# Decoder layer on 8 cores: weight loads among the down columns, cached V by position, and an early partial square

## The edit

Three edits. In the feed-forward part the gate weights of the next group's first block are issued ahead of down column block 3 and the up weights ahead of block 5; TensorE waits for the up weights only after its first gate products. Cached V is given as a second input in the order position, request, column; K has a semaphore of its own and V another, which is waited for ahead of the products with it; the second block of z weights is issued behind K and V, and the output copies of the cache behind the first four SSD states. For the norm ahead of cross-attention, ScalarE squares the first 1536 columns of every tile after the third output block, folds their sum into the bias, and squares the other 512 after the fourth. A few semaphores are merged.

```diff
@@ pe_swa_scores
         pe.wait_ge(*at('dve.sw', 'qTs'))
-        pe.wait_ge(*at('kct', 'all'))
+        pe.wait_ge(*at('kct'))
@@ pe_swa_values
+        pe.wait_ge(*at('vct'))
         for g in range(2):
             b = pe_bank(RL, ('dc', g), ('dve.sw', 'dc', g))
@@ pe_ffn
                 pe.wait_ge(*at('wg%d' % (n % 2), n))
-                pe.wait_ge(*at('wu%d' % (n % 2), n))
...
+                        if c2 == 0 and gi == 0:
+                            pe.wait_ge(*at('wu%d' % (n % 2), n))
                         b = pe_bank(ALL, ('fu', n, c2, gi), ('dve.aT', n, c2, gi))
@@ act_norm_a
-        act.activation(out=sqx if tag == 'in' and t < 8 else xn_of(tag, t)[0:rows], in_=src[0:rows], func=AF.Square,
-                       accum_out=nst[0:rows, s4:s4 + 1]).then_inc(*sig('act.sq', tag, t))
+        c0 = 1536 if tag == 'x' else 0
+        act.activation(out=sqx if tag == 'in' and t < 8 else xn_of(tag, t)[0:rows, c0:D], in_=src[0:rows, c0:D], func=AF.Square,
+                       accum_out=nst[0:rows, s4:s4 + 1]).then_inc(*sig('act.std', 'sq', tag, t))
...
-                       bias=eps_t[0:rows]).then_inc(*sig('act.std', tag, t))
+                       bias=nsq[0:rows, t:t + 1] if tag == 'x' else eps_t[0:rows]).then_inc(*sig('act.std', tag, t))
+    def act_xsq(t):
+        rows = trows(t)
+        act.wait_ge(*at('dve.x1', 2, t))
+        act.activation(out=xn1[t % 2][0:rows, 0:1536], in_=resid[0:rows, t, 0:1536], func=AF.Square,
+                       accum_out=nsq[0:rows, t:t + 1]).then_inc(*sig('act.step'))
+        act.wait_ge(*last('act'))
+        act.activation(out=nsq[0:rows, t:t + 1], in_=nsq[0:rows, t:t + 1], func=AF.Identity, scale=1.0 / D,
+                       bias=eps_t[0:rows]).then_inc(*sig('act.step'))
@@ act_program
         act_sample_y()
+        for t in range(9):
+            act_xsq(t)
         for t in T3:
             act_norm('x', t)
@@ pool_front
-        pool.wait_ge(*at('pe.xs', 11))
-        load_w('z1')
@@ pool_qstage
         pool.dma_start(out=kcT, in_=ckt).then_inc(*sig('kct', by=16))
-        pool.dma_start(out=vc_b, in_=cv.rearrange("b j c -> j b c")).then_inc(*sig('kct', 'all', by=16))
+        pool.dma_start(out=vc_b, in_=cvt).then_inc(*sig('vct', by=16))
+        pool.wait_ge(*at('pe.xs', 11))
+        load_w('z1')
@@ pool_program
             for blk in range(nf // 2):
-                if n >= 2:
-                    pool.wait_ge(*at('pe.ffn', 'fu', n - 2, 1, 2))
-                if n >= 1:
+                if n >= 1 and (blk or f0 == 0):
+                    if n >= 2:
+                        pool.wait_ge(*at('pe.ffn', 'fu', n - 2, 1, 2))
                     load_gu(n)
...
             for cb in range(8 if f0 < 36 else 2):
+                if cb in (3, 5) and f0 < 36:
+                    pool.wait_ge(*at('pe.ffn', 'fu', n - 2, 1, 2))
+                    load_gate_up(n, cb == 5)
                 if m >= 2:
                     pool.wait_ge(*at('pe.fd', m - 2, 8))
@@ sp_program
-        sp.dma_start(out=s_k[:, 0:124, :], in_=ck[:, 4:128, :]).then_inc(*sig('kvold', by=16))
-        sp.dma_start(out=s_v[:, 0:124, :], in_=cv[:, 4:128, :]).then_inc(*sig('kvold', by=16))
         sp.wait_ge(*at('pe.q', 0, 7))
         for s in range(NH):
             sp.dma_start(out=h0f[s], in_=sssm[s]).then_inc(*sig('h0f%d' % s, s, by=16))
+        sp.dma_start(out=s_k[:, 0:124, :], in_=ck[:, 4:128, :]).then_inc(*sig('kvold', by=16))
+        sp.dma_start(out=s_v[:, 0:124, :], in_=cv[:, 4:128, :]).then_inc(*sig('kvold', by=16))
@@ make_in_maps
         m['cv'] = f(np.asarray(inp['cache_swa_v'])[0, sb].reshape(NSB, 128, 128))
+        m['cvt'] = f(m['cv'].transpose(1, 0, 2))
```

More of the change, by code:

```diff
@@ L149, in build @@
     ckt = din("ckt", [128, NSB, 128])
+    cvt = din("cvt", [128, NSB, 128])
     cmk = din("cmk", [NSB, 128, 1024])
@@ L211, in build @@
     mhalf = M.put("mhalf", [128, 1], F32)
+    nsq = M.put("nsq", [128, 9], F32)
     W2_AT = M.top
@@ L2029, in pool_rstd @@
         s4 = t % 4
-        pool.wait_ge(*at('act.sq', tag, t))
+        pool.wait_ge(*at('act.std', 'sq', tag, t))
         pool.tensor_scalar(out=nst[0:rows, 4 + s4:5 + s4], in0=nst[0:rows, s4:s4 + 1], scalar1=1.0 / D, scalar2=EPS, op0=ALU.mult,
-                           op1=ALU.add).then_inc(*sig('pool.ms', tag, t))
-        pool.wait_ge(*at('pool.ms', tag, t))
+                           op1=ALU.add).then_inc(*sig('pool.rstd', 'ms', tag, t))
+        pool.wait_ge(*at('pool.rstd', 'ms', tag, t))
         ptt(nst[0:rows, 8 + s4:9 + s4], nst[0:rows, 4 + s4:5 + s4], mhalf[0:rows], ALU.pow, 'pool.rstd', tag, t)
@@ L2104, in pool_front @@
     def pool_front():
-        pool.memset(v_tok[:, :, :, 64:65], 1.0).then_inc(*sig('pool.vones'))
-        pool.memset(mhalf, -0.5).then_inc(*sig('pool.half'))
+        pool.memset(v_tok[:, :, :, 64:65], 1.0).then_inc(*sig('pool.one', 'v'))
+        pool.memset(mhalf, -0.5).then_inc(*sig('pool.one', 'half'))
         for c4 in range(4):
@@ L2119, in pool_front @@
                 if n - 1 == 7:
-                    pool.wait_ge(*at('pool.half'))
+                    pool.wait_ge(*at('pool.one', 'half'))
                 pool_rstd('in', NA[n - 1])
@@ L2185, in load_cm, with load_gate_up @@
         pool.dma_start(out=mvb[s % 4], in_=cmv[s].rearrange("(mt m) c -> m mt c", m=128)).then_inc(*sig('mv%d' % (s % 4), s, by=16))
+    def load_gate_up(n, up):
+        dst, src, nm = (wu, w_up, 'wu') if up else (wg, w_gate, 'wg')
+        for k0 in range(0, NK, 4):
+            pool.dma_start(out=dst[n % 2][:, k0:k0 + 4], in_=src[n, :, k0:k0 + 4]).then_inc(*sig('%s%d' % (nm, n % 2), n, by=16))
     def load_gu(n):
[L2188 to L2191, removed]
+        load_gate_up(n, False)
+        load_gate_up(n, True)
     def pool_program():
```

## The program it belongs to

```python
def layer(x, pos, ssm0, conv0, kbuf, vbuf, mk, mv, lp):
    mix, ... = mixer(rmsnorm(x, lp['norm_mix']), pos, ssm0, conv0, kbuf, vbuf, lp)
    x = x + mix                                               # mix = concat(SSD heads, attention heads) @ w_out
    x = x + cross_attn(rmsnorm(x, lp['norm_x']), mk, mv, lp)  # 4 heads over 256 memory tokens
    x = x + ffn(rmsnorm(x, lp['norm_ffn']), lp)

def swa_cached(q, kcat, vcat, q_pos, k_pos, sinks):           # samples: cached K and V of 128 positions, and the new ones
    s = jnp.einsum('btgrd,bkgd->bgrtk', qg, kcat).astype(jnp.float32) * HEAD_DIM ** -0.5
    p = sink_softmax(s, mask[None, :, None, None] ...)
    o = jnp.einsum('bgrtk,bkgd->btgrd', p.astype(vcat.dtype), vcat)

def ffn(h, lp):                                               # D_FF = 5632
    return (jax.nn.silu(h @ lp['w_gate']) * (h @ lp['w_up'])) @ lp['w_down']

def rmsnorm(x, w):
    y = x * lax.rsqrt(jnp.mean(x * x, axis=-1, keepdims=True) + EPS) * w
```

## Baseline

| | before |
|---|---|
| median of 3 runs | 1999.34 us (1998.25 to 2087.57) |
| the profiled execution: its own time, its span | 2006.7 us, 2005.5 us |
| spans of the eight cores | 1961.6 to 2005.5 us |
| granted TensorE clock, cores | 0.947 to 0.953 |
| busy TensorE / VectorE / ScalarE / GpSimd | 89% / 39% / 27% / 19% |
| chain that ended last: TensorE, VectorE, DMA, issue, ScalarE | 69%, 9%, 7%, 7%, 5% |
| mean DMA rate of the core | 87 GB/s |

### Its profile

One profiled execution on the slowest core, in us unless ns is written; L12 is line 12 of the kernel. 1 busy time (PEld: TensorE's weight loads), 2 busy tenths in 40 slices (PEclk: granted clock), 3 DMA queues, 4 the chain that ended last, 5 costly groups with the idle time before them and its releaser, 6 DMA issues.

```text
span 2005.5 us, 34083 instructions; the slowest of 8 cores (1961.6 to 2005.5 us)
## 1 busy us (share of the span) xinstructions
PE 1775.4 (89%) x12868; PEld 1003.6 (50%) x12868; DVE 783.9 (39%) x1449; ACT 544.1 (27%) x837; POOL 380.7 (19%) x591
## 2 busy tenths in 40 slices
PE   2898896987877799868899998999999999999997
PEld 1454553433333344434444694448744854584464
DVE  2687663557777323328411230113211420140127
ACT  5775451156565204524400000000010000000104
POOL 0211120145565200023111020100210112020100
PEclk9999998888989799888899999999999999999998
DMA  8840537102131966398345155333732356065334
GB/s 221 148 149 7 74 61 108 43 33 85 43 85 51 166 142 136 84 132 132 53 69 85 23 85 93 51 67 51 114 51 56 54 95 106 5 94 93 64 85 179
DMA packets 72414, 173.95 MB, mean 87 GB/s; under 512 B 10528, under 2 KB 19488, under 8 KB 68640
## 3 DMA queue, kind: packets, MB, share of 16 engines
q0 software_dynamic: 55616, 111.24, 35.4%
q1 hardware_dynamic: 15776, 60.40, 9.7%
q10 hardware_dynamic: 864, 0.15, 0.1%
HBM read 263.58 MB, written 21.42 MB: 142 GB/s over the span
## 4 chain that ended last, share of the span: by engine, by line
PE 69%; DVE 9%; DMA 7%; issue 7%; ACT 5%; POOL 1%; DVEq 0%; SPq 0%; ACTq 0%; POOLq 0%
PE ps L485 59%; DMA wu<-w_up 3%; PE ps L632 2%; DVE state L1483 2%; DMA xine<-xpv 2%; PE ps L644 2%; DMA vc_b<-cv 2%; ACT xn L1077 2%; DVE cacc L1553 1%; PE ps L659 1%; DMA wblk<-cmk 1%; DVE rden L1902 1%; PE ps L704 1%; PE ps L705 1%; DVE h0f L1483 1%
## 5 line engine op out<-in xcount | busy, mean ns | idle before, releaser
L485 PE MATMUL ps<-mixT,wg 128*128 128x512 bf16 (+1 forms) x2112 | 354.0, 322 | 18.3 <-DMA wu<-w_up 16.9
L485 PE MATMUL ps<-mixT,wu 128*128 128x512 bf16 (+1 forms) x2112 | 346.0, 317 | 0.0
L1446 ACT ACTIVATE sg<-ps 128x512 f32<-128x512 f32 x132 | 62.4, 473 | 880.2 <-PE ps L485 876.6
L1483 DVE TENSOR_TENSOR aT<-sg,ps 128x512 bf16<-128x512 f32 x132 | 70.1, 532 | 591.0 <-PE ps L485 590.5
L485 PE MATMUL ps<-wd,aT 128*128 128x256 bf16 x2432 | 271.0, 273 | 4.5 <-DVE aT L1483 3.5
L485 PEld LDWEIGHTS ps<-mixT,wg 128*128 128x128 bf16 x2112 | 163.2, 99 | 191.1 <-issue 29.8
L485 PEld LDWEIGHTS ps<-wd,aT 128*128 128x128 bf16 x2432 | 235.6, 98 | 32.1 <-issue 5.3
L485 PEld LDWEIGHTS ps<-mixT,wu 128*128 128x128 bf16 x2112 | 161.3, 98 | 166.1
L1483 DVE TENSOR_TENSOR resid<-resid,ps 128x256 f32<-128x256 f32 (+1 forms) x344 | 157.1, 463 | 176.0 <-PE ps L485 173.5
L485 PE MATMUL ps<-wblk,mixT 128*128 128x512 bf16 (+1 forms) x576 | 128.5, 384 | 1.2 <-ACT mixT L1279 1.2
L1553 DVE SCALAR_TENSOR_TENSOR cacc<-cbuf,cw,cacc 128x512 f32<-128x512 f32 x132 | 98.9, 750 | 51.3 <-ACT cacc L1112 41.7
(11 more groups left out here) (305 smaller groups left out, 2027.3 us busy)
## 6 DMA issues: line engine op xcount, KB each, us to landing
wg<-w_gate POOLq DMA_DIRECT2D x88, 256.0 KB, 7.6
wu<-w_up POOLq DMA_DIRECT2D x88, 256.0 KB, 11.1
wd<-w_down POOLq DMA_DIRECT2D x50, 320.0 KB, 5.8
xin<-xo SPq DMA_DIRECT2D x8, 1024.0 KB, 6.1
h0f<-sssm SPq DMA_DIRECT2D x16, 512.0 KB, 5.3
s_ssm<-h0f SPq DMA_DIRECT2D x16, 512.0 KB, 3.9
wblk<-w_out POOLq DMA_DIRECT2D x16, 512.0 KB, 16.0
xin<-xo SPq DMA_DIRECT2D x32, 256.0 KB, 10.1
```

The source lines that it names most:

```text
L485: i = pe.matmul(out, lhsT=lhs[k], rhs=rhs[k], start=(k == 0), stop=(k == n - 1))
L1446: act.activation(out=sg[k % 2][:, 0:gsz], in_=bank(B.of[('fg', n, c2, gi)])[:, 0:gsz], func=AF.Silu).then_inc(*sig('act.sg', n, c2, gi))
L1483: dve.tensor_tensor(out=out, in0=in0, in1=in1, op=op).then_inc(*sig(*(mark or ('dve.step',))))
```

## Measured

The kernel now needs 1.4% less time.

| | before | after |
|---|---|---|
| median of 4 runs | 1999.08 us | 1970.62 us |
| ratio of after to before, 95% interval | | 0.986 (0.9841 to 0.9879) |
| profiled execution: its own time, its span | 2006.7, 2005.5 us | 1970.1, 1968.9 us |
| spans of the eight cores | 1961.6 to 2005.5 us | 1954.0 to 1968.9 us |
| slowest core | 7 | 0 |

The change made the kernel 28.5 us faster, 1.4%. The cores' spans also came closer together: before they differed by 44 us, after by 15 us.

What follows compares the result with a forecast made beforehand. TensorE, busy 89% of the span, was taken to bound the kernel. Terms 16.9 - 2 + 11.2 + 1 + 5 = 32 us took 1999.3 to about 1967 us, range 1952 to 1984 us.

Steps and rivals of the forecast that it cites:

- Feed-forward: At feed-forward group boundaries, TensorE's four waits for up weights, 16.9 us, all go, with 2 us put back.
- late down blocks: In the feed-forward part, 2 us put back for down weight blocks that come late once gate and up move among them.
- A clock term of 1 us: In the cached attention stretch, granted at a clock of 0.85, 1 us was expected back.
- The down blocks held back by gate and up in the queue: Feed-forward queue: gate and up transfers delay 24 following down blocks by 3 us each, costing 72 us, for about 2035 us.
- Cached K and V: Ahead of the attention scores, TensorE's whole 11.2 us wait for cached V goes, plus 1 us from the clock.
- The early square: Last output block: the shorter ScalarE square wins nothing per tile; the end waits of 3.58 and 2.77 us shrink by about 5 us.

## Review

### Why the prediction was right, and which terms were off

The forecast was 1967 us and the measured time is 1970.6 us, with a gain of 28.5 us where 32 us were summed. The main cause of the gain is that TensorE no longer stands still at the four boundaries from down columns to the next group's gate products. It had waited there for up weights that were issued only after the last down columns. On the slowest core those waits were 16.9 us, the matmuls behind them lost another 8.0 us to the lower clock, and with the loads moved ahead alone the kernel took 0.9882 of its time (23.6 us less). That the sum came within 3.5 us of the gain is partly luck: alone, the feed-forward part gave 3.9 us more than was summed for it, cached K and V gave 4.2 us less, and the two errors cancel.

- **Feed-forward, summed as 16.9 us of waits less 2 us for late down blocks, 14.9 us.** Undersized in the central value. The direction and the small price were right: new waits for down columns are 1.2 to 5.3 us per core. What the term left out is the slow matmuls behind each pause, 8.0 us on that core: 16 matmuls took 5.14 to 6.20 us instead of 3.45 us. The edit alone measured 18.8 us, with an interval of 11.6 to 26.0 us that holds 14.9 us too; but the stage of the slowest core went from 1012 us to 991 us, and the moved loads alone measured 23.6 us (17.6 to 29.6). A clock term of 1 us was in the sum, but for another stretch, the cached attention. The Trainium skill, page TensorE: Matmul & The Clock Gate, section HAM oscillation — how this bites in real kernels, describes the same sequence of a pause for a transfer and slow matmuls behind it, and prices it at half of the time spent at the lower clock. The trace agrees on the sequence; half would be 3.45 us if all 16 matmuls went at 1.2 GHz, and 1.69 to 2.75 us were lost, as the clock rose again among them.
- **The down blocks held back by gate and up in the queue, the strongest way to a slower time, 72 us for 24 blocks.** It did not come. By the edit five blocks follow the gate load in each of four groups, 20 and not 24, which would be 60 us. There are such waits, at most 5.3 us per core in all. A few cost some clock too: after one of 1.92 us on core 0, 64 matmuls of 256 columns took 8.81 us where the block before took 7.15 us.
- **Cached K and V, 11.2 us and 1 us for the clock.** Oversized. The 11.2 us was the wait of core 7 in the profiled execution, and the other seven cores of the same execution waited 3.1 to 10.0 us. That execution took 2006.7 us, 7.6 us above the median. The edit alone measured 8.0 us. The reason as given was right: the scores don't read V. Giving K its own semaphore, with every transfer where it was, measured 8.6 us, although V still took 31.4 us to land. So the new layout and the new order are not what counted. The 1 us for the clock did not come. The 16 query products behind the scores took 4.63 us from start to start behind the 11.2 us wait and take 4.8 us or more now, behind a wait of 1.93 us for ScalarE. From the first query product to the last it was 93.9 us on core 7 before and is 83.3 us on core 0 after, 10.6 us less and so not more than the wait.
- **The early square, 5 us at the end and nothing per tile.** The size came out (5.0 us alone, with an interval of 0.4 to 9.8 us; the stretch is 4.4 us shorter), but by luck, as the split was wrong. ScalarE's 4.64 us per tile and TensorE's 3.62 + 1.05 = 4.67 us looked like a tie, but the modelled durations overlap by some 0.3 us: with the shorter square the tiles went by 4.34 us. Up to the transposes ahead of the last two waits that makes 2.0 us. The two waits shrank from 3.58 and 2.77 us to 2.39 and 2.30 us, 1.7 us and not 5. The remaining 0.8 us is clock: the 16 transposes between these waits took 1.87 us at a granted clock of 0.50 before and take 1.05 us at 1.00 now.
- **One core read for a maximum of eight.** The sum was made on core 7, the slowest. After the change core 0 is the slowest, and it began its query products at 301 us, where core 7 had begun at 297 us before. The difference between these two cores is 36.6 us, more than the medians' 28.5 us. It is 21.0 us in the feed-forward stage, 10.6 us in the query stage, 4.4 us in the last output block, and 4.7 us between that block and the feed-forward stage, less 3.9 us by which core 0 came later to the query stage and 0.2 us elsewhere. The 4.7 us are no term of the change as far as the record shows: core 7 had waited 13.1 us for cached memory keys, the longest of its eight cores, and core 0 waits 8.5 us, while no edit touches that transfer. Each core before had such waits of its own length, so one core's waits are not what the maximum of eight gets back. The 3.5 us missing from the 32 us are within the interval of the gain, 24 to 32 us.

### What to carry to other kernels

A wait of TensorE between two dense stretches can cost more than its own length, by the matmuls behind it: here 16.9 us of waits took another 8.0 us. Where one wait covers two transfers, let the first work that needs only one of them go ahead; a semaphore for K alone gave all that the whole edit of K and V gave, and moving one wait behind one group of products gave 13.4 of 18.8 us with every transfer unchanged. When a term is read from the slowest core of one execution, read the same wait on the other cores before it is taken in full: the 11.2 us for V was the largest of eight, and the edit gave 8.0 us. A period of TensorE is read from start to start, as adding the durations gave 4.67 us where 4.34 us was possible.

### What the runs showed of the hardware

- The clock fell behind some short pauses and not behind others, and the length of the pause alone did not decide. In the kernel before, 16 matmuls behind a pause of 2.80 us took 5.14 us, as long as behind one of 4.45 us. In the kernel with only the wait moved, 16 matmuls took 5.13 us behind a pause of 2.45 us, but 3.45 us (full clock) behind 2.75 us and 1.56 us. In the kernel after, 64 matmuls of 256 columns took 8.81 us behind 1.92 us and 7.15 us (full clock) behind 1.79 us.
- A DMA of 512 KB that landed 17.0 to 24.1 us after its issue, behind 2 MB of other weights and beside 2 MB of output copies, landed after 5.1 to 7.2 us when it was issued ahead of them. Which of the two slowed it was not separated.
- Of two neighbouring cores (0 and 1, 2 and 3, 4 and 5, 6 and 7) the one that came later to the feed-forward part waited longer for the same transfers. In the profiled execution of the kernel before, the wait for up weights was 5.9 to 17.1 us over the eight cores, 3.6 to 10.9 us longer on the later core of each pair, and the two ended 16 to 23 us apart; with the feed-forward edit alone they ended 4.5 to 11.0 us apart. The slowest core, which the metric takes, is a later one of a pair. Why the pairs part was not tested.
